# A decoder layer on one core: V1 in its own buffer, activation sums on VectorE, activation loads in pieces, last pair's splits kept in SBUF

## The edit

- V1 gets a buffer of its own, `VB` (the second half of `RS`, where TB4 was). `v1` no longer waits for TB3; `t22`, which writes `B22`, does. TB4 is written over `B21`.
- The four activation sums of a pair go from POOL (`x_sums`) to DVE (`x_sum`). The twelve sums T1, T3 and T4 ahead of the up stage go from POOL to DVE too (`t1`, `t3`, `t4`), and T1 and T4 stand between the splits there. On DVE the last residual block goes ahead of all but one normalisation, and the last reciprocal two operations further ahead. POOL keeps the weight sums.
- The orders of `up` on ACT and DVE are written anew. ACT takes C11 right behind `w(0)`, and the copies of the last two sums stand around it; B22 is squared late, so the storing order is now B11, B21, B22, TB1, TB2, TB3, TB4 (`XPOS`, `store_b`).
- Down groups take pairs in another order: group 0 pairs 0 and 1, group 1 pairs 14 and 15, then 2 and 3 and so on (`k_group`). The splits of pair 15 are written straight to the `XX` slots of group 1 (`x_out`), are not stored, and PE waits for them by `xl5`.
- `load_xd` of the next group is spread over the four steps: operands 0, 1 at d = 0, then 2, 3, then 4, 5, then 6. PE waits for each operand by itself (`ring`). The first group's loads begin in pair 15, behind its first product.

```diff
-XPOS = (1, 5, 4, 3, 2, 6, 0)
+XPOS = (0, 5, 4, 3, 1, 6, 2)
...
-    B22, TB4 = RS[:, 0, :], RS[:, 1, :]
+    B22, VB = RS[:, 0, :], RS[:, 1, :]
...
+    def x_out(p, i, x):
+
+        if isinstance(p, int) and p == UP - 1:
+            return xd(1, i)[:, 1, x, :]
+        return XS[:, XPOS[i], x, :].bitcast(F32R)
+
+    def ring_count(g, i):
+
+        return 16 * (3 if i < 2 else 2) + (32 * g + 32 if isinstance(g, int) and g == 0 else 32 * g + 16)
+
+    def k_group(g):
+
+        if isinstance(g, int):
+            return 0 if g == 0 else UP // 2 - 1 if g == 1 else g - 1
+        return g - 1
...
-            store_x(p, 6, 1)
-            store_x(p, 0, 2)
-            store_x(p, 4, 3)
+            store_x(p, 0, 1)
+            store_x(p, 4, 2)
+            store_x(p, 6, 3)
 
         def load_down(b, n, g, d):
 
...
+            pairs = 16 if not isinstance(g, int) or g > 1 else 2 if g == 0 else 15
             sp.wait_ge(s["pd5"], free)
-            sp.wait_ge(xbo, 48 * (2 * g + 2 if isinstance(g, int) else UP))
-            sp.wait_ge(xto, 64 * (2 * g + 2 if isinstance(g, int) else UP))
-            for k in range(2):
+            sp.wait_ge(xbo, 48 * min(pairs, UP - 1))
+            sp.wait_ge(xto, 64 * min(pairs, UP - 1))
+            for k in range(1 if isinstance(g, int) and g == 1 else 2):
                 sp.dma_start(xd(b, i)[:, k].rearrange("p x n -> p (x n)").bitcast(F32),
-                             xd_d[bass.ds(2 * g + k, 1), :, i + 1, :].rearrange("o p n -> (o p) n")).then_inc(xdi[b], 16)
+                             xd_d[bass.ds(2 * k_group(g) + k, 1), :, i + 1, :].rearrange("o p n -> (o p) n")).then_inc(ring[i], 16)
 
...
+        load_xd(0, 0, 0, 7 * p + 1)
         sp.wait_ge(s["wl5"], 7 * UP)
         load_down(0, 0, 0, 0)
         load_down(1, 1, 0, 1)
+        for i in range(1, 7):
+            load_xd(0, 0, i, 7 * p + i // 2 + 1)
         store_t(p - 1)
-        for i in range(7):
-            load_xd(0, 0, i, 7 * p + i // 2 + 1)
-            if i == 4:
-                store_x(p, 6, 1)
-        store_x(p, 0, 2)
-        store_x(p, 4, 3)
-        store_t(p)
 
...
-                    if d == 0:
-                        for i in range(7):
-                            load_xd(1, 1, i, 7 * UP - 7 + (7 + i) // 2 + 1)
-                elif d == 0 and not last:
-                    for i in range(7):
-                        load_xd(g + 1, 1 - b, i, 7 * (P0 - 1) + i + 1)
+                if not last:
+                    for i in ((0, 1), (2, 3), (4, 5), (6,))[d]:
+                        load_xd(g + 1, 1 - b, i, 7 * (UP + 4 * g) + i + 1)
...
-        def x_sums(p):
-
-            first = isinstance(p, int) and p == 0
-            pool.wait_ge(s["b5"], 4 * p + 4)
-            for j, (out, a, b) in enumerate(((TB1, B12, B11), (TB2, B22, B12), (TB3, B22, TB1), (TB4, B21, TB3))):
-                if not first:
-                    pool.wait_ge(s["xl5"], 7 * (p - 1) + 4 + j)
-                if j >= 2:
-                    pool.wait_ge(s["tt5"], 4 * p + 2 * j - 3)
-                pool.tensor_tensor(out, a, b, ALU.subtract).then_inc(s["tt5"], 1)
-
         def up(p):
-            if not (isinstance(p, int) and p == 0):
-                x_sums(p - 1)
             up_sums(p + 1)
             up_last_sum(p + 1)
 
         up(0)
-        up(1)
-        with pool.Fori(2, UP - 1) as p:
+        with pool.Fori(1, UP - 1) as p:
             up(p)
-        x_sums(UP - 2)
         down_sums(UP, 0, 7 * UP)
         down_last_sum(UP, 0)
-        x_sums(UP - 1)
 
...
         def bhi(p, i, src, n=None):
 
             if n is not None:
                 act.wait_ge(s["b5"], 4 * p + n)
+            if isinstance(p, int) and p == UP - 1:
+                act.wait_ge(s["pd5"], 7 * p + (7 + i) // 2 + 1)
+            elif not (isinstance(p, int) and p == 0):
+                act.wait_ge(xbo if XPOS[i] < 3 else xto, (48 if XPOS[i] < 3 else 64) * p)
+            act.activation(x_out(p, i, 0), src, ACT.Copy).then_inc(s["xh5"], 1)
+
+        def thi(p, j):
+            i, src = ((3, TB1), (2, TB2), (1, TB3), (5, B21))[j]
+            act.wait_ge(s["tt5"], 4 * p + j + 1)
+            bhi(p, i, src)
+
+        def square5(p, n, buf):
+            act.activation(buf, buf, ACT.Square).then_inc(s["b5"], 1)
+
+        def relu5(p, n, buf):
+            act.activation(buf, buf, ACT.Relu).then_inc(s["rl5"], 1)
+
+        def c11(p):
+            act.wait_ge(s["pd5"], prod(p, 4))
             if not (isinstance(p, int) and p == 0):
-                act.wait_ge(xbo if XPOS[i] < 3 else xto, (48 if XPOS[i] < 3 else 64) * p)
-            act.activation(XS[:, XPOS[i], 0, :].bitcast(F32R), src, ACT.Copy).then_inc(s["xh5"], 1)
-
-        def thi(p):
-            for j, (i, src) in enumerate(((3, TB1), (2, TB2), (1, TB3), (5, TB4))):
-                act.wait_ge(s["tt5"], 4 * p + j + 1)
-                bhi(p, i, src)
+                act.wait_ge(s["tt5"], 4 * (p - 1) + 1)
+            act.activation(two(B11), acc(0), ACT.Relu).then_inc(s["c11c"], 1)
 
...
-                relu2(p - 1, 3, B12)
+                relu5(p - 1, 3, B12)
+                act.wait_ge(s["rl5"], 3 * p)
+                square5(p - 1, 4, B12)
                 s1_copy(p, UB[:])
-                thi(p - 1)
+                thi(p - 1, 0)
+                thi(p - 1, 1)
+            else:
+                act.wait_ge(s["xl2"], len(XSEQ))
             w(0)
+            c11(p)
+            if not first:
+                thi(p - 1, 2)
+            act.wait_ge(s["c11c"], p + 1)
+            square5(p, 1, B11)
+            if not first:
+                thi(p - 1, 3)
+            bhi(p, 0, B11, 1)
+            w(1)
+            w(2)
+            w(3)
             act.wait_ge(s["t22c"], p + 1)
-            if first:
-                act.wait_ge(s["xl2"], len(XSEQ))
-            relu2(p, 1, B22)
-            bhi(p, 6, B22, 1)
-            for i in range(1, 4):
-                w(i)
-            act.wait_ge(s["pd5"], prod(p, 4))
-            if not first:
-                act.wait_ge(s["tt5"], 4 * (p - 1) + 1)
-            act.activation(two(B11), acc(0), ACT.Relu).then_inc(s["c11c"], 1)
-            act.wait_ge(s["c11c"], p + 1)
-            act.activation(B11, B11, ACT.Square).then_inc(s["b5"], 1)
-            bhi(p, 0, B11, 2)
+            relu5(p, 1, B22)
             w(4)
             act.wait_ge(s["c21c"], p + 1)
-            relu2(p, 2, B21)
+            relu5(p, 2, B21)
+            w(5)
+            act.wait_ge(s["rl5"], 3 * p + 1)
+            square5(p, 2, B22)
+            act.wait_ge(s["rl5"], 3 * p + 2)
+            square5(p, 3, B21)
             bhi(p, 4, B21, 3)
-            w(5)
+            bhi(p, 6, B22, 2)
 
...
-                    if d == 0 and i == 0:
-                        pe.wait_ge(xdi[b], 112 * (g - b) + 224)
+                    if d == 0:
+                        pe.wait_ge(ring[i], ring_count(g, i))
+                        if isinstance(g, int) and g == 1:
+                            pe.wait_ge(s["xl5"], 7 * UP - 6 + XPOS[i])
...
+        def t3(k):
+            dve.wait_ge(s["hb"], 7 + 2 * k)
+            dve.wait_ge(s["smp"], 1)
+            dve.tensor_tensor(half(k, 1), half(k + 4, 1), half(k, 1), ALU.subtract).then_inc(s["tb"], 1)
+
+        def t1(k):
+            dve.wait_ge(s["t2b"], k + 1)
+            dve.tensor_tensor(half(k, 0), half(k + 4, 1), T2B[:, k, :], ALU.subtract).then_inc(s["tb"], 1)
+
+        def t4(k):
+            dve.wait_ge(s["t2b"], k + 1)
+            dve.tensor_tensor(half(k + 4, 0), half(k + 4, 0), T2B[:, k, :], ALU.subtract).then_inc(s["tb"], 1)
+
...
         up_lo(0, 6)
         rstd(1)
         hb(0, 0)
-        hb(1, 0)
         residual(KT - 1, 2)
         xlo(0, 0)
+        hb(1, 0)
         hb(2, 0)
         xlo(0, 1)
+        rstd(2)
         hb(3, 0)
         xlo(0, 2)
-        rstd(2)
-        xlo(0, 3)
-        dve.wait_ge(s["rstd_done"], 3)
         hb(7, 0)
         hb(0, 1)
         hb(4, 1)
+        xlo(0, 3)
         samples()
-        for k in range(3):
+        t3(0)
+        xlo(4, 0)
+        for k in range(1, 4):
+            hb(k, 1)
+            hb(k + 4, 1)
+            t3(k)
             xlo(4, k)
-            hb(1 + k, 1)
-            hb(5 + k, 1)
-        xlo(4, 3)
+        t2(0)
         for k in range(4):
-            t2(k)
             xlo(2, k)
+            if k < 3:
+                t2(k + 1)
             xlo(1, k)
+        t1(0)
+        for k in range(4):
+            if k < 3:
+                t1(k + 1)
+            xlo(3, k)
...
         def v1(p):
             dve.wait_ge(s["u2c"], p + 1)
             dve.wait_ge(s["pd5"], prod(p, 2))
+            if not (isinstance(p, int) and p == 0):
+                dve.wait_ge(s["t22c"], p)
+            dve.tensor_tensor(two(VB), acc(2), two(UB[:]), ALU.add).then_inc(s["v1c"], 1)
+
+        def t22(p):
+            dve.wait_ge(s["v1c"], p + 1)
+            dve.wait_ge(s["pd5"], prod(p, 3))
             if isinstance(p, int) and p == 0:
```

(51 more changed lines are left out.)

69 lines of the change are left out of this document (29 added, 40 removed).

## What the kernel has to compute

```python
    h = _rmsnorm(x, g2n) * (1 + sc2) + sh2
    x = x + gt2 * (jnp.square(jax.nn.relu(h @ w_up)) @ w_down)
    return x, new_conv, C1, n1, m1
```

## The kernel as it stood

| | us |
|---|---|
| median of 3 runs | 1859.27 (1859.17 to 1861.34) |
| the profiled execution | 1869.97 |
| its span, first to last instruction | 1868.2 |
| PE busy | 1738.0 (93%) |
| DVE busy | 1021.4 (55%) |
| ACT busy | 661.7 (35%) |
| POOL busy | 385.2 (21%) |
| mean granted PE clock | 0.964 |

### One profiled run, no edit

The page is one execution under the profiler, slowest core; times in us unless marked ns, Lnnn a source line. Parts: engine busy times, 40 slices in busy tenths (PEclk is TensorE's granted clock), DMA queues, the critical chain, the costliest instruction groups (busy, mean ns, idle before and its releaser), DMA issues.

```text
span 1868.2 us, 31598 instructions
## 1 busy us (share of the span) xinstructions
PE 1738.0 (93%) x11702; PEld 1668.8 (89%) x11702; DVE 1021.4 (55%) x1796; ACT 661.7 (35%) x1261; POOL 385.2 (21%) x322
## 2 busy tenths in 40 slices
PE   7999999999999999999999589899899589999997
PEld 3899999999999999999999489899899589999996
DVE  3644325444454445333354886777776356666678
ACT  5443323322333223222233355555555222222223
POOL 0000000000000000000001355555554233434343
PEclk9999999999999999999999789999999789999999
DMA  8444534322233220211233125555556955556532
GB/s 299 136 140 145 182 113 126 98 70 60 74 85 96 79 62 22 79 45 45 81 105 115 35 104 208 209 209 209 209 209 242 360 209 204 217 208 223 209 138 105
DMA packets 211653, 269.29 MB, mean 144 GB/s; under 512 B 18923, under 2 KB 163223, under 8 KB 211590
## 3 DMA queue, kind: packets, MB, share of 16 engines
q1 hardware_dynamic: 204870, 259.79, 40.9%
q10 hardware_dynamic: 6720, 8.67, 1.4%
HBM read 185.74 MB, written 82.68 MB: 144 GB/s over the span
## 4 chain that ended last, share of the span: by engine, by line
PE 64%; DVE 12%; issue 9%; ACT 6%; DMA 4%; POOL 4%; SPq 1%; DVEq 0%; POOLq 0%; ACTq 0%
PE PS L1280 43%; PE PS L1497 11%; DVE WHL L2030 3%; PE PS L1208 2%; POOL RG L735 2%; ACT RG L1113 2%; DMA WR<-in_w_down 2%; PE PS L1333 1%; POOL RS L735 1%; PE PS L1224 1%; DVE RG L1566 1%; ACT RG L1103 1%; ACT RG L1105 1%; DMA XX<-xd_d 1%; DMA RG<-xm_d 1%
## 5 line engine op out<-in xcount | busy, mean ns | idle before, releaser
L1497 PE MATMUL PS<-XX,WHL 128*128 128x264 f32 x5376 | 704.2, 295 | 97.3 <-DVE RS L2124 27.7
L1497 PEld LDWEIGHTS PS<-XX,WHL 128*128 128x128 f32 x5376 | 695.2, 198 | 106.4 <-issue 51.4
L1280 PE MATMUL PS<-XH,whi 128*128 128x352 f32 x1728 | 562.5, 326 | 1.8 <-issue 1.8
L1280 PE MATMUL PS<-XH,wlo 128*128 128x352 f32 x1728 | 555.7, 322 | 0.0
L1280 PE MATMUL PS<-XL,whi 128*128 128x352 f32 x1728 | 555.0, 321 | 0.0
L1280 PEld LDWEIGHTS PS<-XH,whi 128*128 128x128 f32 x1728 | 324.8, 188 | 7.2 <-issue 5.3
L1280 PEld LDWEIGHTS PS<-XL,whi 128*128 128x128 f32 x1728 | 325.6, 188 | 0.9
L1280 PEld LDWEIGHTS PS<-XH,wlo 128*128 128x128 f32 x1728 | 325.0, 188 | 0.0
L685 POOL TENSOR_TENSOR WS_<-WR 128x256 f32<-128x256 f32 (+1 forms) x48 | 52.9, 1103 | 1086.9 <-DMA WR<-in_w_up 1012.3
L1571 DVE TENSOR_TENSOR wlo<-raw,whi 128x1024 fp32r<-128x1024 f32 x72 | 88.0, 1222 | 107.2 <-ACT whi L827 106.3
L2145 DVE TENSOR_TENSOR RG<-RG 128x528 fp32r<-128x528 f32 x80 | 83.2, 1042 | 89.9 <-ACT RG L1113 87.9
(11 more groups left out here) (325 smaller groups left out, 1824.0 us busy)
## 6 DMA issues: line engine op xcount, KB each, us to landing
xd_d<-RG SPq DMA_DIRECT2D x112, 528.0 KB, 2.7
XX<-xd_d SPq DMA_DIRECT2D x112, 528.0 KB, 9.6
raw<-in_w_in SPq DMA_DIRECT2D x64, 512.0 KB, 5.0
araw<-in_w_ada SPq DMA_DIRECT2D x48, 512.0 KB, 5.2
WR<-in_w_up SPq DMA_DIRECT2D x16, 1024.0 KB, 5.5
WR<-in_w_down SPq DMA_DIRECT2D x32, 512.0 KB, 4.3
zp_d<-zr ACTq DMA_DIRECT2D x16, 512.0 KB, 2.7
Z<-zp_d SPq DMA_DIRECT2D x8, 1024.0 KB, 5.8
```

The lines of the kernel that those rows point to most:

```text
L1280: ins = pe.matmul(PB[:, bank, 0:BLK], w[:, w0:w0 + P], x[:, k, a0:a1], start=(k == 0 and j == 0), stop=(k == n_k - 1 and j == 2))
L1497: ins = pe.matmul(acc(ACC[i])[:, u, :], w[wx], x[xx], start=(i < 4 and k == 0 and j == 0), stop=(k == n_k - 1 and j == 2), skip_group_chec ...
```

## Expected

PE was taken as busy almost throughout, its gaps being the loss; 6 ahead of the up stage, 36 up loop, 27 seam and 31 down groups make 100, so 1859.3 - 100 gives 1760, range 1745 to 1776 (0.62).

## On the chip

The kernel now needs 5.3% less time.

The changed kernel takes **1760.94 us** (median of 4 runs, 1759.53 to 1763.54) against 1860.3 for the kernel before in the same comparison (1859.17 to 1861.54): a ratio of 0.947, 95% interval 0.945 to 0.948. The forecast was 1760. The total was right. What was not: the reason for the gain of the up loop, what the missing stores of the last pair are worth, and the step from the profiled execution to the median.

The account below looks back on a forecast made before the run.

Parts of the forecast that it names:

- ahead of the up stage: Stretch before up pair 1: twelve sums moved from POOL to DVE gain 6, bounds 0 and 11.
- up loop: Up stage pairs 1 to 15: V1 comes early, PE becomes the bound at 20.78 a pair, gain 36.
- seam: Change from up to down: loss falls from 36.2 to 9.2, gain 27.
- down groups: Down stage: at most four load halves ahead of a weight load instead of 14, gain 31.
- V1 may write B22 only then: Old up loop: V1 is late because it must wait until POOL's sums end at 1320.21.
- with VB that wait is gone: Up loop: V1's own buffer removes its wait for POOL's sums; V1 then stands behind T12 and four sums.
- (b): Rival, up loop: bound by DVE's order at 21.5 a pair, 11 back, 1771; 0.11 alone.
- (d): Rival, up loop: DVE and POOL in lockstep through the whole pair, 35.4 a pair, slower at 1978; 0.03.
- The contention of the weight sums: Ahead of the up stage: POOL's three weight sums of pair 1 beside DVE, 1.77 instead of 0.70 each, cost 3.2.
- the late bound of 40.6: Seam: first residual rows land at 40.6 in pair 15's time at the slowest load rate, 31.7 at 413 GB/s.
- only make the queue shorter: Seam: the stores that are gone (3.7 MB) and half of group 1's loads do no more than shorten the load queue.
- and I keep that difference: Final sum: the median stays 10.7 below the profiled execution, so 1859.3 - 100 gives 1760.

Follow-up runs that it names:

- before_vb: Kernel before with one edit: V1 in its own buffer, u2 and V1 ahead of the four splits on DVE, sums still on POOL; 1860.66 us, ratio 1.000.
- all_at_once: Changed kernel, but all loads of the next down group started at d = 0, PE still waiting operand by operand; 1784.07 us, ratio 0.961.
- late_t22: Changed kernel with T22 moved back on DVE, behind the splits and the first weight split; 1771.45 us, ratio 0.951.

## Looking back

### Why the prediction was right, step by step

| term of the sum | predicted | by the two profiles | by the runs |
|---|---|---|---|
| ahead of the up stage | 6 | 7.1 | 5.9 (undone) |
| up loop | 36 | 40.5 | 39.3 with the orders alone, 0 with VB or the sums alone |
| seam | 27 | 27.3 | 12.6 lost without the kept pair |
| down groups | 31 | 32.5 | 20 (alone), 17 (undone) |

The two profiles add up to 107.4; with 2.7 of the mixer and 0.2 of the tail that is the 110.4 between their spans, where the medians differ by 99.4.

**The bound.** Right: the gaps of PE were the loss, and PE's own time is what is left. The pair's floor was sized from 168 matmuls that start anew, 20.78; in an unbroken run a pair is 20.51, and 15 times 0.27 is the 4 by which the up loop gave more than the 36.5 of its sum.

**The up loop.** The layout of the new order was right and held to 0.9 us: V1 and T12 early, C11 in time, nothing late. What it was set against was wrong. The step "V1 may write B22 only then" named the wait for TB3, and "with VB that wait is gone" gave the buffer the credit. In the earlier trace rows TB3 ends at 1320.21; one period earlier it ended at 1296.93 and V1 started at 1300.88, behind a split in DVE's own queue. VB alone and the sums alone give 0, the orders alone give all but about 1. The layout counted the right thing because it followed both queues of the new order; I did not lay out the old one the same way, and so never saw that the old order is a ring that does not contain PE.

**The sums on DVE.** Taken at 0.71, bounded at 1.77: they take 0.70 (L2171). The lower end was right, and rivals (b) and (d) fell, (d) by far: no DVE operation in the up loop is held but a few splits and weights beside POOL's weight sums.

**The start.** Sized at 6, found 7.1 in the two profiles (9.9 in pair 1's start, less 2.7 by which the mixer happened to end earlier) and 5.9 when undone. The contention of the weight sums that the prediction named is there (1.78 at 1049.97).

**The seam.** Loss 8.8 (two steps in 29.3 from 1396.3) for 9.2, but made up otherwise. The gap ahead of product 5 was 4.97 for 7.6. The lower clock behind it cost 2.4 (24 matmuls in 5.59 for 3.2) for the 1.5 taken. The residual rows landed 38.7 into the last pair's time, near the late bound of 40.6, where the sum had them in time; the gated sum waited 3.7 for them, of which PE felt 0.39. At full clock PE would have waited for them some 2.8 (an estimate: 2.4 + 0.39), so the two misses hid each other: that the total fits is luck in part. The sentence on the stores that are gone ("only make the queue shorter") failed: undone, they cost 12.6, most of it through a wait of ACT for the buffer that the stores read (7.1 more ahead of product 5), and 4.78 through the queue itself.

**The groups.** The mechanism was right, from both sides, and no gap is left in 28 steps. The size was that of one execution. The step that failed is "and I keep that difference": the profiled execution was 10.7 above the median, and 6 of that (31.0 against 25.1) lay in the very loss that the change removes, so it could not be kept. The changed kernel's profiled execution is not above its median at all (1759.53 against 1760.94). If the groups gave about 25 in the median rather than 31 (an estimate from those five executions, three of them of other kernels), the up loop's 4.5 and the start's 1 made up for it: 7 + 40.5 + 27.3 + 25 = 100. The number 1760 owes something to that luck.

### What to carry to other kernels

When PE waits a little in every turn of a loop, follow the queues of the other engines from one event to its own next occurrence: if that ring closes without PE and is longer than PE's own time, its length is the loop's time. Taking one wait away (a buffer, an engine) then only shows the next member, while an order that shortens the ring below PE's time gave all of it at once here. Take the loss to be removed from several executions, or from several stages that repeat, before subtracting it from a median. A buffer that is written again at the end of a stage is as late as the stores that read it, so look where in the queue these stand.

### What the runs showed of the hardware

A gap at the same place is followed by a lower clock in one execution and not in another, and its length does not tell which. The first row is of the kernel before, the second of before_vb, at the start of the same group; the second profile of the kernel before has 41.30 there behind 2.55:

```profile
1603.30 42.66 PE L1497 MATMUL PS<-XX,WHL 128*128 128x264 f32 x336 [2.75 <-DVE RG L2221]
1600.45 41.30 PE L1499 MATMUL PS<-XX,WHL 128*128 128x264 f32 x336 [3.00 <-DVE RG L2225]
```

In all_at_once gaps of up to 3.3 cost no clock in any group (41.1 to 41.3). Gaps of 0.36 in each pair cost none (168 in 20.70 to 20.78 in every pair of late_t22).

DVE operations that read two SBUF tiles take up to 1.57 to 1.78 beside POOL and 0.70 alone, and a stretch in which both are busy goes at that pace for both the earlier trace rows. V1, which reads one PSUM and one SBUF tile, took 0.69 while POOL's weight sum ran (1300.88, beside the sum from 1300.36 to 1302.09). Yet 0.18 us on every split (1009 against 825 ns) changed nothing where PE was the bound.
